# A depthwise convolution on 32x32 tiles of TensorE, with the layer-norm sums taken chunk by chunk

## The edit

Each tap becomes 16 matmuls of 32 x 32: row tile `i` holds 32 channels, column tile `j` a quarter (128 columns) of the prompt. The output of channels `i`, quarter `j` therefore lands on partitions `32j` of bank `4+i`. VectorE evicts the four banks with the bias in one instruction into `vst`, and SyncE carries the 16 pieces to their own partitions in `v` by 16 DMAs of 16 KB. GpSimd makes the 31 diagonals of a chunk in one instruction, in place of ScalarE's copies and of the sample taps, which go to VectorE. VectorE adds up the chunks as they arrive, subtracts the mean of the first four chunks, and sums the squares of what is left; the variance is finished on 5 small columns. The first two `pw2` products are interleaved.

```diff
-TP = [8] * (DC - 2) + [12, 15]
+QUARTERS = 4
+QT = NP // QUARTERS
+SB = 32
+EARLY = DC // 2
+STAT_AFTER = {EARLY: (0, 1, 4), EARLY + 1: (2, 5), EARLY + 2: (3, 6), EARLY + 3: (7,)}
...
-        CONV = ps[:, 4, :]
+        CONV = ps[:, 4:8, 0:QT]
+        RELAY = 16 * QUARTERS * P // SB
...
+            def relay(c):
+                sp.wait_ge(conv_used, c + 1)
+                for i in range(P // SB):
+                    for j in range(QUARTERS):
+                        sp.dma_start(v[SB * i:SB * (i + 1), c, j * QT:(j + 1) * QT],
+                                     vst[SB * j:SB * (j + 1), c % 2, i, :]).then_inc(v_in, 16)
+            load(2, split(2))
+            for c in range(DC):
+                load(c + 3, split(c + 3))
+                relay(c)
...
+            def diagonals(c):
...
+                pf.tensor_tensor(diag[:, c % 2, :, :], ident4.unsqueeze(1).to_broadcast([P, TAPS, SB]),
+                                 w.unsqueeze(2).to_broadcast([P, TAPS, SB]), ALU.mult).then_inc(diag_out, 1)
...
+            def sample_taps(c):
...
+                for t in range(NT):
+                    df.tensor_tensor(tap[:, :, t, :], exs[:, c, :, t:t + TAPS], w, ALU.mult).then_inc(dve_at, 1)
...
+                link(df.tensor_reduce(vs.rearrange("p (b t) -> p b t", t=NT), tap[:, :, :, :], AX.X, ALU.add))
+                link(df.tensor_scalar(vs, vs, V("b_dw", c), None, ALU.add))
+            def evict(c):
+                dve.wait_ge(conv_mm, c + 1)
+                if c >= 2:
+                    dve.wait_ge(v_in, RELAY * (c - 1))
...
+                df.tensor_tensor(vst[:, c % 2, :, :], CONV, bias, ALU.add).then_inc(conv_used, 1)
+            def statistics(c):
+                dve.wait_ge(v_in, RELAY * (c + 1))
+                if c < EARLY:
+                    add_to(acc[:, :], v[:, c, :], c == 0)
...
+                    return
+                for k in STAT_AFTER[c]:
+                    df.tensor_tensor(v[:, k, :], v[:, k, :], mean[:, :], ALU.subtract).then_inc(sq_src, 1)
...
+                    add_to(acc[:, :], v[:, k, :], k == 0)
+                    square_to(acc2[:, :], k == 0)
             gates(0)
             gated(0)
-            for c in range(DC):
-                third = (TAPS - TP[c]) // 3
-                taps(c, range(TP[c], TP[c] + third))
+            sample_taps(0)
+            for c in range(DC):
+                if c > 0:
+                    statistics(c - 1)
                 if c + 1 < DC:
                     gates(c + 1)
...
+                    gated(c + 1)
+                    sample_taps(c + 1)
...
+                evict(c)
+            statistics(DC - 1)
...
-                for k in range(TP[c]):
-                    m = tf.matmul(CONV, diag[:, c % 2, k, :], ext[:, c, k:k + NP], start=(k == 0), stop=(k == TP[c] - 1))
+                for k in range(TAPS):
+                    for i in range(P // SB):
+                        for j in range(QUARTERS):
+                            part = slice(SB * i, SB * (i + 1))
+                            m = tf.matmul(ps[SB * j:SB * (j + 1), 4 + i, 0:QT], diag[part, c % 2, k, :],
+                                          ext[part, c, j * QT + k:(j + 1) * QT + k], start=(k == 0), stop=(k == TAPS - 1))
                 m.then_inc(conv_mm, 1)
...
-            for c in range(DC):
-                product(U_PW2 + c, mh, ml, c == 0)
...
+            product_pair(U_PW2, mh, ml)
+            for c in range(2, DC):
+                product(U_PW2 + c, mh, ml)
```

More of the change, by code:

```diff
@@ L63 @@
                 ("b_pw1", 2 * DC), ("b_dw", DC), ("g_cln", DC), ("b_cln", DC), ("b_pw2", DC), ("g_ckv", KC),
-                ("g_q", QC), ("w_dw", DC * TAPS)):
+                ("g_q", QC), ("w_dw", DC * TAPS), ("b_dw4", DC * QUARTERS)):
     VEC[name] = at
@@ L69 @@
 CON, at = {}, 0
-for name, n in (("ident", P), ("ones", P), ("mask", NP), ("maskn", 2 * NS), ("ident32", NS)):
+for name, n in (("ident", P), ("ones", P), ("mask", NP), ("maskn", 2 * NS), ("ident4", SB)):
     CON[name] = at
@@ L214, in decoder_program @@
         v = sb("v", [P, DC, T], F32, conv_mem)
-        diag = sb("diag", [P, 2, max(TP), P], F32, conv_mem)
+        diag = sb("diag", [P, 2, TAPS, SB], F32, conv_mem)
+        vst = sb("vst", [P, 2, P // SB, QT], F32, conv_mem)
+        mean, acc2 = sb("mean", [P, T], F32, conv_mem), sb("acc2", [P, T], F32, conv_mem)
+        invd = sb("invd", [P, P], F32, conv_mem)
+        sm, var, rs = sb("sm", [P, 5, 2], F32, conv_mem), sb("var", [P, 5], F32, conv_mem), sb("rs", [P, 5], F32, conv_mem)
         tap = sb("tap", [P, NB, NT, TAPS], F32, conv_mem)
@@ L274, in decoder_program @@
         diag_out, conv_mm, conv_used = sem("diag_out"), sem("conv_mm"), sem("conv_used")
-        taps_s = sem("taps_s")
-        mean_mm = sem("mean_mm")
+        v_in = sem("v_in")
+        half_sum, half_mm, mean_out = sem("half_sum"), sem("half_mm"), sem("mean_out")
+        stat_in, mean_mm, small_mm, var_out, rs_out, rs_mm = (
+            sem(n) for n in ("stat_in", "mean_mm", "small_mm", "var_out", "rs_out", "rs_mm"))
         y_in = sem("y_in")
@@ L308, in decoder_program @@
         cos, sin = rope[:, 0, :], rope[:, 1, :]
-        ident32 = con[0:NS, CON["ident32"]:CON["ident32"] + NS]
+        ident4 = con[:, CON["ident4"]:CON["ident4"] + SB]
+        ident32 = ident4[0:NS, :]
         def V(name, c=0):
@@ L335, in decoder_program @@
         SUMS = ps[:, 6:8, 0:HALF]
-        CONV = ps[:, 4, :]
+        CONV = ps[:, 4:8, 0:QT]
+        RELAY = 16 * QUARTERS * P // SB
+        blocks5 = [slice(j * P, (j + 1) * P) for j in range(4)] + [slice(T - P, T)]
+        RSTD = ps[:, 4:6, :].rearrange("p a b -> p (a b)")[:, 0:T]
         def keys_at(n):
@@ L410, in _ @@
             sp.dma_start(wuv[:, :, :, :], w_uv.rearrange("(c p) h v -> p c h v", p=P)).then_inc(s_att, 16)
-            for n in range(2, MB[0]):
+            def relay(c):
[8 more added lines that the diff above has]
+                relay(c)
+            for n in range(DC + 3, MB[0]):
                 load(n, split(n))
@@ L466, in mlp @@
                     low(LASTF[layer] + j)
+            def diagonals(c):
+                pool.wait_ge(s_con, 16)
+                if c >= 2:
+                    pool.wait_ge(conv_mm, c - 1)
+                w = vec[:, VEC["w_dw"] + c * TAPS:VEC["w_dw"] + (c + 1) * TAPS]
+                pf.tensor_tensor(diag[:, c % 2, :, :], ident4.unsqueeze(1).to_broadcast([P, TAPS, SB]),
+                                 w.unsqueeze(2).to_broadcast([P, TAPS, SB]), ALU.mult).then_inc(diag_out, 1)
             low(0)
@@ L470, in _ @@
             low(2)
-            pool.wait_ge(w_lo, 3)
+            low(3)
+            diagonals(0)
+            pool.wait_ge(diag_out, 1)
+            pool.wait_ge(w_lo, 4)
             pf.memset(qs[64:128, KC, :, :], 0.0).then_inc(zeros, 1)
@@ L482, in _ @@
                 pf.tensor_tensor(rows[:, b, :], rows[:, b, :], r0[:, :], ALU.add).then_inc(pool_at, 1)
-            pool_n = CPS + NB
             for c in range(DC):
@@ L488, in _ @@
                     low(2 * c + 2)
[L489 to L503, removed]
+                    low(2 * c + 3)
+                if c + 1 < DC:
+                    diagonals(c + 1)
             for u in range(2 * DC + 2, ML[0]):
@@ L614, in _ @@
                     ahead(2 * c)
-                if c >= 2:
-                    act.wait_ge(conv_mm, c - 1)
-                for k in range(TP[c]):
-                    af.activation(diag[:, c % 2, k, :], ident, ACT.Copy, scale=V("w_dw", c * TAPS + k)).then_inc(diag_out, 1)
                 ahead(2 * c + 1)
+                for k in STAT_AFTER.get(c - 2, ()):
+                    sq_in()
+                    square(v[:, k, :])
                 gate_()
@@ L622, in _ @@
             load_roots()
-            for c in range(DC):
-                sq_in()
-                square(v[:, c, :])
-            root_of(D, 1)
+            for c in (DC - 2, DC - 1):
+                for k in STAT_AFTER[c]:
+                    sq_in()
+                    square(v[:, k, :])
+            root_in()
+            act.wait_ge(var_out, 1)
+            af.activation(rs[:, :], var[:, :], ACT.Sqrt, bias=eps[:, 1:2], scale=1.0).then_inc(root, 1)
             y_ = Seq(act, y_in)
@@ L886, in _ @@
             link(df.memset(ext[:, :, 0:HIST], 0.0))
+            link(df.memset(invd[:, :], 1.0 / D))
             dve.wait_ge(s_vec, 16)
@@ L908, in gated @@
                 dve.wait_ge(u_out, 2 * c + 2)
[L910 to L924, removed]
+            def sample_taps(c):
+                w = vec[:, VEC["w_dw"] + c * TAPS:VEC["w_dw"] + (c + 1) * TAPS].unsqueeze(1).to_broadcast([P, NB, TAPS])
+                for t in range(NT):
+                    df.tensor_tensor(tap[:, :, t, :], exs[:, c, :, t:t + TAPS], w, ALU.mult).then_inc(dve_at, 1)
+                own(NT)
+                vs = v[:, c, NP:T]
+                link(df.tensor_reduce(vs.rearrange("p (b t) -> p b t", t=NT), tap[:, :, :, :], AX.X, ALU.add))
```

(132 more changed lines are left out.)

## The computation

```python
def conv_module(h, hist, w_pw1, b_pw1, w_dw, b_dw, g_ln, b_ln, w_pw2, b_pw2):
    a = h @ w_pw1 + b_pw1
    u = a[..., :D_MODEL] * jax.nn.sigmoid(a[..., D_MODEL:])
    ext = jnp.concatenate([hist.astype(u.dtype), u], axis=1)
    v = lax.conv_general_dilated(ext, w_dw[:, None, :], (1,), 'VALID',   # 31 taps per channel
                                 dimension_numbers=('NWC', 'WIO', 'NWC'),
                                 feature_group_count=D_MODEL) + b_dw
    v = layernorm(v, g_ln, b_ln)
    y = jax.nn.silu(v) @ w_pw2 + b_pw2
    return y, ext[:, -(CONV_WIDTH - 1):]
```

## Baseline

| | before |
|---|---|
| time, median of 3 runs (lowest to highest) | 1648.35 us (1647.05 to 1652.03) |
| the profiled execution: its time, its span | 1650.34 us, 1648.5 us |
| mean granted TensorE clock | 0.961 |
| PE busy | 1501.5 us (91%), 11246 matmuls |
| VectorE busy | 888.9 us (54%) |
| ScalarE busy | 509.7 us (31%) |
| GpSimd busy | 599.5 us (36%) |
| convolution matmuls (L1265) | 81.2 us in 150 records of 75 matmuls; 31.2 us idle before them, released by VectorE L940 |
| shares of the chain that ended last | PE 72%, DVE 18%, issue 5%, ACT 4% |

### Its profile

One profiled execution on the slowest core, in us unless ns is written; L12 is line 12 of the kernel. 1 busy time (PEld: TensorE's weight loads), 2 busy tenths in 40 slices (PEclk: granted clock), 3 DMA queues, 4 the chain that ended last, 5 costly groups with the idle time before them and its releaser, 6 DMA issues.

```text
span 1648.5 us, 26451 instructions
## 1 busy us (share of the span) xinstructions
PE 1501.5 (91%) x11246; PEld 1366.7 (83%) x11246; DVE 888.9 (54%) x1192; ACT 509.7 (31%) x836; POOL 599.5 (36%) x373
## 2 busy tenths in 40 slices
PE   6989877799999999998889978989899999999996
PEld 6667537799999999998777765666699999999995
DVE  5999976461433415576665554445346325152455
ACT  5222215221222212343554443333233222121232
POOL 3574522243444434332111124332033444443442
PEclk9989889899999999999999998999899999999998
DMA  8201103922223232321000126556112223232321
GB/s 216 57 26 52 51 0 37 93 78 90 90 79 99 76 102 77 129 78 46 30 30 29 52 72 268 198 218 230 64 52 91 90 79 101 76 102 76 99 80 55
DMA packets 131830, 147.04 MB, mean 89 GB/s; under 512 B 22752, under 2 KB 123232, under 8 KB 127520
## 3 DMA queue, kind: packets, MB, share of 16 engines
q1 hardware_dynamic: 124576, 103.86, 22.6%
q0 software_dynamic: 7168, 41.95, 6.8%
HBM read 141.76 MB, written 4.03 MB: 88 GB/s over the span
## 4 chain that ended last, share of the span: by engine, by line
PE 72%; DVE 18%; issue 5%; ACT 4%; POOL 0%; DMA 0%; another core or an unknown queue 0%; DVEq 0%; SPq 0%; ACTq 0%; POOLq 0%; PEldq 0%
PE ps L1239 57%; PE ps L1450 5%; DVE v L922 4%; DVE sq L922 3%; PE ps L1461 3%; PE ps L1509 2%; DVE sq L920 1%; DVE rstd L877 1%; DVE t L881 1%; DVE v L918 1%; PE ps L1410 1%; PE ps L1353 1%; DVE acc L870 1%; DVE stat L1076 1%; PE ps L1411 1%
## 5 line engine op out<-in xcount | busy, mean ns | idle before, releaser
L459 POOL TENSOR_TENSOR wl<-raw,wh 128x1024 fp32r<-128x1024 f32 (+1 forms) x181 | 443.4, 2452 | 698.4 <-ACT wh L572 698.3
L572 ACT ACTIVATE wh<-raw 128x1024 fp32r<-128x1024 f32 (+1 forms) x181 | 189.3, 1046 | 679.7 <-PE ps L1239 658.1
L1239 PE MATMUL ps<-xh,wh 128*128 128x272 f32 (+1 forms) x1504 | 317.9, 293 | 32.7 <-DVE xl L858 13.1
L1239 PE MATMUL ps<-xh,wl 128*128 128x272 f32 (+1 forms) x1504 | 312.9, 290 | 0.0
L1239 PE MATMUL ps<-xl,wh 128*128 128x272 f32 (+1 forms) x1504 | 312.6, 290 | 0.0
L1239 PE MATMUL ps<-mh,wh 128*128 128x272 f32 x1376 | 288.1, 291 | 18.7 <-DVE ml L856 10.2
L1239 PE MATMUL ps<-ml,wh 128*128 128x272 f32 x1376 | 286.3, 290 | 0.9 <-issue 0.9
L1239 PE MATMUL ps<-mh,wl 128*128 128x272 f32 x1376 | 286.6, 290 | 0.0
L1239 PEld LDWEIGHTS ps<-xh,wh 128*128 128x128 f32 x1504 | 237.1, 190 | 39.1 <-POOL wl L459 26.9
L1239 PEld LDWEIGHTS ps<-xl,wh 128*128 128x128 f32 x1504 | 237.4, 190 | 0.7
L1239 PEld LDWEIGHTS ps<-xh,wl 128*128 128x128 f32 x1504 | 236.4, 190 | 0.7
(11 more groups left out here) (185 smaller groups left out, 1693.4 us busy)
## 6 DMA issues: line engine op xcount, KB each, us to landing
raw<-w_up SPq DMA_DIRECT2D x32, 1024.0 KB, 5.3
raw<-w_down SPq DMA_DIRECT2D x32, 1024.0 KB, 5.0
raw<-w_pw SPq DMA_DIRECT2D x16, 512.0 KB, 5.2
raw<-w_pw SPq DMA_DIRECT2D x4, 1024.0 KB, 5.0
raw<-w_o SPq DMA_DIRECT2D x4, 1024.0 KB, 5.0
raw<-w_dq SPq DMA_DIRECT2D x3, 1024.0 KB, 5.4
raw<-w_uq SPq DMA_DIRECT2D x4, 768.0 KB, 4.5
x<-xT SPq DMA_DIRECT2D x4, 544.0 KB, 7.3
```

Of the source, the lines that this page charges most:

```text
L459: pf.tensor_tensor(weight(wl, u), weight_raw(u), f32(weight(wh, u)), ALU.subtract).then_inc(w_lo, 1)
L572: af.activation(weight(wh, u), weight_raw(u), ACT.Copy).then_inc(w_hi, 1)
L1239: m = tf.matmul(ps[:, 2 * (u % 2) + bank, 0:width], w[:, k, :], a[:, k, part], start=(k == 0 and n == 0), stop=(k == nk - 1 and n == 2))
```

## Forecast, written ahead of the run

Before the change VectorE paces the first 252 us at 25.8 us a chunk; afterwards TensorE needs 21.5. Normalised chunks start near 237, 15 us earlier, and interleaving gives about 6: from 1648 to 1627 us, range 1600 to 1700.

## On the chip

Run time went up by 8.4%.

| | before | after |
|---|---|---|
| time, median (lowest to highest) | 1647.7 us (1644.63 to 1652.03) | 1785.91 us (1783.95 to 1791.7) |
| span of the profiled execution | 1648.5 us | 1781.2 us |
| mean granted TensorE clock | 0.961 | 0.909 |
| matmul records | 11246 | 19006 |
| VectorE busy | 888.9 us | 771.5 us |

The ratio after to before is 1.084, 95% interval 1.0821 to 1.0859: slower by 138 us.

A forecast was written before the change was run, and what follows sets the result against it.

The forecast's parts named there:

- What set the pace before: First 252 us: VectorE's chunks end 25.8 us apart, and TensorE, with 12.5 us of products and some 10 of taps, waits.
- the price of the taps: Convolution on TensorE: two passes of about 115 ns per tap, 7 us a chunk, 9 allowed for weight loads not hidden.
- the forecast's own sum: Up to the normalised chunks: chunk 0's taps end near 54, four chunks later 140, last three 212, normalised chunks near 237.
- The slow way that the prediction named: Taps: weight loads follow at 34 ns, 34 us a chunk, kernel near 1800 us; chance of slower by over 0.3%: 0.36.
- The relay and the tail: Per chunk, 16 issues make 12 us, about 13 with landing; after the last chunk, relay, statistics and root add about 25.
- VectorE's squares: Three iterations that sum squares: two or three chunks at about 3 us stretch them; last three add 28, 25 and 19.
- The interleaved pair: Two products interleaved where TensorE waits for each normalised chunk: about 6 us gained.

## Afterwards

### Why the kernel became slower, and where the prediction failed

The main cause: the convolution became bound by the supply of instructions. Each tap is 16 tiles in two passes, 32 weight loads and 32 matmuls, so a chunk takes 1984 TensorE instructions. They arrive 256 at a time, and where TensorE runs through them faster, it stands idle until the next 256 are there, 3.5 to 4.0 us after the last ones. A chunk's taps took 26 to 30 us, mostly at half clock; but 256 instructions that ran at full clock, in 1.62 us in place of 2.39, brought the next ones no sooner. When a hardware loop of four taps ran as many loads and matmuls (part of the filter repeated), the kernel fell from 1785.91 to 1685.77 us, so 100 of the 138 us lost go with this stall. With half the columns and half the weights in each instruction it stayed at 1783.61, and with the loop's repeated taps written out it was 1789.02.

Point by point:

- **What set the pace before** was right: VectorE, a chunk every 25.8 us, with TensorE waiting. The change did free VectorE, which afterwards waited 20 to 21 us for TensorE in each of the first four chunks.
- **The failed step** is the price of the taps: with all 16 tiles overlapping a chunk's taps were to take 7 us, and 9 were allowed. The price came from four column tiles with 512 columns each, which need few instructions for their time; 16 tiles of 128 columns ask for 16 times as many in the same time, four times for the shorter stream and four for the tiles side by side. The forecast priced streaming and weight loads and left out where instructions come from. It measured 28.6 us in the first chunk (45.11 to the next product at 73.68). With 28.6 in place of 9, the forecast's own sum puts the taps of chunk 0 at 74, four chunks later 238, the last eviction at 349 (TensorE's 41.1, 41.1 and 28.6 us then outlast VectorE's 28, 25 and 19), the normalised chunks at 374 in place of 237, and the kernel at 1764 us. So this one term explains 137 of the 159 us by which the forecast missed; the normalised chunks came at 394.6, and 16 of the 21 us left are the exchange below.
- **Even without the stall** the taps were mis-sized: from the loop they take 14.4 us a chunk (14.5 ns a pair at full clock), not 9, and with 12.1 us of products a chunk lasts 26.5 us, slightly more than the 25.8 of the kernel before. So at the loop's pace the move gains nothing per chunk.
- **The slow way that the prediction named** had nearly the right time, 1800 us, for the wrong reason: it took weight loads one after another at 34 ns. Inside a burst the pairs start 12.8 ns apart at full clock and 18.8 at half clock, and halving the weight columns changed nothing. That the time came near is luck.
- **The exchange of the early mean** had no term at all. In the fifth chunk TensorE sums the first four, VectorE makes their mean, and TensorE waits for it. In the changed kernel this chunk took 57.4 us beside 41.4 for the one before it. With the taps in the loop it was 48.7 beside 26.5; with the exchange left out as well, that chunk took 26.7 us and the ratio to the kernel before fell from 1.022 to 1.0087.
- **The relay and the tail** were right: the 16 DMA issues that carry a chunk to its own partitions took 10.0 to 12.4 us (12 forecast), and 25 us pass from the last eviction to the normalised chunks, as forecast. In the changed kernel the relay was hidden behind TensorE except in that exchange and after the last chunk. VectorE's squares were hidden there too, and the forecast had their price nearly right: it gave the last three chunks 28, 25 and 19 us, and with the taps in the loop, where VectorE sets their pace, they took 28.5, 24.5 and 18.4.
- **The interleaved pair** (the first two products behind the normalised chunks, run in turns) was to give 6 us and gave nothing visible: the third addition to the residual stream came 27.6 us after the first normalised chunk (422.18 less 394.61) against 26.9 before (278.69 less 251.78). The third product waited 2.9 us for GpSimd's half of its weights, whose split had waited until the pair ended.
- **The end.** The normalised chunks came 142.8 us later, the spans differ by 132.7 us. Some 10 us came back in later stages that the diff doesn't touch, most of it in the attention of the samples; no run looked into why. Part of it may be spread: from the normalised chunks to the end the changed kernel took 1386.6 us, and the two runs with the taps written out otherwise, alike in those stages, 1388.7 and 1394.5 (before: 1396.7).

The Trainium skill bears on the cause in "Runtime: NRT & Kernel Launch", section Instruction fetch mechanics. It says that each engine's instructions are refilled in 16 KiB blocks of 256 instructions; the trace agrees, with bursts of 128 pairs and 60 more packets of 16.4 KB. It also says that crossing a block costs little because it is mostly hidden, and that kernels prefer unrolling since a branch breaks the fetching ahead. The first comes out the other way here: TensorE started nothing for 1.1 to 2.5 us at the ends of full blocks. Of the second, the preference for unrolling does not hold here, since the loop was 100 us faster; but the Trainium skill ties the stall to a branch target outside the two blocks held, and this loop's body is one block long, so that the trace does not speak against the rule itself.

What stays open: what takes the 3.5 us between two blocks (a packet itself is under way for about 1 us), why TensorE still waited once in four of the looped kernel's chunks, and why that kernel alone lost 6 us in the first MLP's loop, with 18 more packets there. No kernel whose loop computes all 31 taps was tried.

### What to carry to other kernels

Count instructions as well as columns when work is cut into smaller tiles: here TensorE was given 256 instructions per 3.5 to 4.0 us, about 14 to 16 ns each, and pairs of load and matmul that take less than some 28 ns were bound by that. Idle time released by "issue" in bursts of one length is the sign, and the test is to put the same instructions in a loop or to halve the work of each: here the first helped and the second didn't, so fewer or repeated instructions would help and faster ones wouldn't. A mean that one engine must hand to another in the middle of a pipeline puts the latencies behind it in sight, here 22 us for one exchange once the stall was gone.

### What the runs showed of the hardware that was not expected

- Written-out TensorE code of short instructions came at 256 instructions per 3.46 to 4.02 us (once 4.9), at full and at half clock; a hardware loop with a body of 256 instructions, run seven times, went at 14.5 ns a pair, without a gap in four of the eight chunks and with one gap in each of the others.
- A loop did not always spare the fetching: in the looped kernel the first MLP's loop, the same code as in every other run, had 18 packets of instructions that no other run shows there, and TensorE stood idle 6.0 us in 200 us of it, where the changed kernel had no idle time.
- The granted clock followed the stall: in the first chunk it was 1.00 (2.4 GHz) in the first burst of the taps, 0.50 (1.2 GHz) a few microseconds later, after the first gap, and stayed there for the rest of the taps; in the looped kernel it was 1.00 through a whole chunk, and its mean over the execution 0.959. So the mean clock of the execution, 0.909, is a result of the stall and not its cause: in the bursts at full clock the next one came no sooner.
- From the loop, 16 tiles of 32x32 took 14.5 ns a pair, that is 232 ns for one pass of 128 columns in all 16, twice the 115 ns that the prediction took for it. What limits a pair there wasn't tried; in the written-out code a burst at full clock went at 12.8 ns a pair (1.62 us for 128).
